# First two key tiles interleaved in one loop, smaller first loads, and the squares of x on GpSimd moved behind the low parts

## The chip, the cores and the metric

The kernel runs on all 8 cores of one Trainium2 chip, each with its own copy of the program and of the inputs. A core has TensorE (PE), VectorE (DVE), ScalarE (ACT), GpSimd (POOL) and SyncE (SP, which here only issues DMAs). The metric is the device time in microseconds of the slowest of the 8 cores. Cores don't talk to each other: every core computes the keys of all 512 tokens again and the output of its own 64 tokens.

## The reference, cut to what matters

```python
h = rms_norm(x, attn_norm)                    # x: 512 x 1024
qa, ka, va, cq, ckv, kr, gates = split(h @ w_in)
ya = diff_attention(rms_norm(qa), rms_norm(ka), va, rel_bias, lam)   # 4 heads x 2 maps of 128
yb = causal_attention(...)                    # 8 heads, from cq and ckv
x = x + (sigmoid(g0) * (ya @ da_proj) + sigmoid(g1) * (yb @ mla_proj)) @ w_out
x = x + peer(rms_norm(x))                     # top 16 experts per head, rows gathered from a table
```

The change touches only the beginning: the first products `x @ w_ka`, from which the keys `ka` come, and the sum of squares of x, from which the norm comes.

## The kernel before, in words

x lies transposed in `ring[0]`, 8 chunks of 128 rows x 512 tokens. A product of full precision is made of three products of rounded numbers: `weights_hi(k)` on ScalarE copies key tile k (128x1024) as its high part into `w_part[k % 2][0]`, and `weights_lo(k)` on VectorE subtracts that from the weights into `w_part[k % 2][1]`. In the same way ScalarE makes the high part of each chunk of x (`x_part[0]`, times a gain, line 810), and VectorE its low part (`x_part[1]`, line 1132). `PASSES` are high x high, high weights x low x, and low weights x high x. `key_product(k)` (line 450) makes 8 chunks x 3 passes = 24 matmuls of 512 columns into `bank[2 + k % 2]`.

Before, `key_product(0)` waits at each chunk for the low part of that chunk of x (semaphore `x_lo`), and `key_product(1)` for the low part of its weights, which VectorE makes after all eight low parts of x. Between the two stand two small products for the position bias (lines 519 and 520), and behind them one of ones with the squares of the core's own tokens (524).

GpSimd squares each chunk of x and adds the squares up (lines 395 and 397: 8 squares, 7 additions), from the time when the chunk lands. When it is through it signals `x_summed`. TensorE waits for that behind `key_product(3)` and sums over partitions (line 529, `sum_mm`). SyncE waits for it too, before it loads a new tile into the ring's slot 0, where x was.

The order of work is written out by hand: each engine runs its own list in program order and waits on semaphores. The ring has 4 slots of 2 MB. Item n of `STREAM` goes to slot n % 4, when item n - 4 has been used (`used`), and SyncE issues the items in order, so that a wait holds back all that stand behind it. Behind the key tiles come `qa0` and `qa1` (query weights), `ka1` (key tiles 4 to 7), `gate0`, `gate1`, `cq`, `ckv` and so on. By hand too is the order of the first loads on SyncE: key tile 0, four pieces of x, three small inputs, key tiles 1 to 3.

At the end of the kernel, 64 rounds of expert rows are gathered by GpSimd's DMAs and multiplied. It begins when the first expert is chosen.

Of the kernel before, what the change touches and what calls it, by code (L numbers as in the profile page):

```python
# [71 lines left out]
STREAM = ([("x", DC * T), ("ka0", DC * T), ("qa0", DC * T), ("qa1", DC * T), ("ka1", DC * T), ("gate0", DC * T),  # L72
# [31 lines left out]
def program(nc, dram, out):  # L104
# [230 lines left out]
    with stack, nc.Block() as block:  # L335
        @block.sync
        def _(sp):

            for n, part in ((1, 0), (0, 0), (0, 1), (0, 2), (0, 3), (1, 1), (1, 2), (1, 3)):
                if (n, part) == (1, 1):  # L340
                    sp.dma_start(hoT[:], dram["x_ownT"][:, :, :]).then_inc(own_in, 16)
                    sp.dma_start(onehot[:], dram["onehot"][:, :]).then_inc(rel_in, 16)
                    sp.dma_start(relb[0:BUCKETS, :], dram["rel_bias"][:, :]).then_inc(rel_in, 16)
                cols = slice(part * SLOT // IN_PARTS, (part + 1) * SLOT // IN_PARTS)
                sp.dma_start(ring[n][:, cols], (dram["xT"], dram["w"][1])[n][:, cols]).then_inc((x_in, ka_in)[n][part], 16)
# [74 lines left out]
        def _(pe):  # L420
# [385 lines left out]
        def _(act):  # L806
# [15 lines left out]
            def weights_hi(k):  # L822
# [228 lines left out]
        def _(dve):  # L1051
# [450 lines left out]
```

## Time and profile before

| what | us |
|---|---|
| time of the kernel before, median of 3 | 440.28 (439.72 to 442.56) |
| time of the profiled execution | 442.15 |
| span of its slowest core (core 7) | 440.3 |
| spans of its other cores | 432.4 to 440.2 |
| busy TensorE / VectorE / ScalarE / GpSimd on core 7 | 335.2 / 212.4 / 145.3 / 84.1 |

The profiled execution took 442.15 us, of which 1.85 us lie outside the span of core 7, and it is 1.87 us longer than the median. All rows below are of core 7, where nothing else is said, and their times count from the start of its span.

### The profile page before, as it was taken

The page shows a single profiled execution, that of the slowest core. Times are in us where ns is not written, and L with a number is a line of the kernel's source. Part 1 is how long each engine was busy: PE and PEld are TensorE (multiplying, and loading weights), DVE is VectorE, ACT ScalarE, POOL GpSimd, SP SyncE. Part 2 cuts the span into 40 slices and gives each one's busy share as a digit, 9 for nine tenths or more (in the row PEclk, how much of TensorE's full clock was granted, in tenths as well). Part 3 has the DMA queues.
Part 4 walks back from the last instruction along what each step waited for, and adds up shares of the span by engine and source line. Part 5 has one row for each costly group of instructions (what it writes and reads, how often), then busy time and mean ns, then how long its engine had stood idle before and what let it go on. Part 6 is the DMA issues. An engine that isn't in the chain of part 4 may idle for free.

```text
span 440.3 us, 4366 instructions; the slowest of 8 cores (432.4 to 440.3 us)
## 1 busy us (share of the span) xinstructions
PE 335.2 (76%) x1550; PEld 162.6 (37%) x1550; DVE 212.4 (48%) x448; ACT 145.3 (33%) x330; POOL 84.1 (19%) x89
## 2 busy tenths in 40 slices
PE   0699999999999999999978541666176566656655
PEld 0367767677555568566545100110010001010100
DVE  1953433223486790021259969536953434334342
ACT  2541542264357744141122423321331212121221
POOL 1991000000000000000006140523152323232200
PEclk9998989899989999988999695755575555555556
DMA  7999975936296498899936999999999999999992
GB/s 165 276 347 337 279 254 172 330 110 204 107 314 235 144 318 301 285 323 347 307 147 223 297 336 342 340 346 340 343 342 325 339 333 342 338 331 354 345 322 121
DMA packets 15672, 125.06 MB, mean 284 GB/s; under 512 B 1791, under 2 KB 1919, under 8 KB 4004
## 3 DMA queue, kind: packets, MB, share of 16 engines
q0 software_dynamic: 9504, 68.16, 45.9%
q1 hardware_dynamic: 5708, 55.39, 38.3%
q10 hardware_dynamic: 440, 1.24, 0.9%
q8 instruction: 12, 0.20, 0.2%
q14 instruction: 8, 0.07, 0.1%
HBM read 124.52 MB, written 0.27 MB: 283 GB/s over the span
## 4 chain that ended last, share of the span: by engine, by line
PE 48%; DMA 33%; DVE 11%; ACT 2%; issue 2%; POOL 2%; SPq 0%; POOLq 0%; ACTq 0%
DMA ring<-in_experts,chosen 31%; PE wide_bank L428 14%; PE wide_bank L450 13%; PE wide_bank L800 4%; PE wide_bank L649 3%; PE wide_bank L457 3%; DVE x_part L1132 3%; DVE region_c L1380 2%; POOL ring L414 2%; DMA ring<-in_xT 2%; PE wide_bank L474 2%; PE wide_bank L657 2%; PE wide_bank L496 1%; PE wide_bank L510 1%; PE wide_bank L494 1%
## 5 line engine op out<-in xcount | busy, mean ns | idle before, releaser
L800 PE MATMUL wide_bank<-ring,region_c 128*64 128x512 f32 x256 | 112.2, 988 | 81.9 <-ACT region_c L810 81.9
L414 POOL DMA_INDIRECT ring<-in_experts,chosen x64 | 60.1, 939 | 315.2 <-DVE chosen L1341 188.2
L1380 DVE CUSTOM_DVE_ANT_0 region_c<-ring,wide_bank 128x1024 f32<-128x1024 f32 x64 | 78.1, 1221 | 86.8 <-DMA ring<-in_experts,chosen 85.4
L800 PEld LDWEIGHTS wide_bank<-ring,region_c 128*64 128x64 f32 x256 | 19.3, 195 | 173.5 <-ACT region_c L810 166.0
L450 PE MATMUL wide_bank<-x_part,w_part 128*128 128x512 f32 x264 | 69.2, 417 | 15.0 <-DVE x_part L1132 14.8
L1042 ACT ACTIVATE region_b<-region_b,small 128x1 f32<-128x1 f32 x64 | 18.8, 293 | 140.3 <-DVE region_b L1380 140.2
L450 PEld LDWEIGHTS wide_bank<-x_part,w_part 128*128 128x128 f32 x264 | 51.1, 199 | 31.5 <-issue 15.5
L1058 DVE TENSOR_TENSOR w_part<-ring,w_part 128x1024 fp32r<-128x1024 f32 x11 | 15.6, 1419 | 46.4 <-ACT w_part L810 46.2
L428 PE MATMUL wide_bank<-ring,hoT 128*64 128x256 f32 x192 | 23.4, 400 | 0.0
L838 ACT ACTIVATE room_a<-wide_bank 128x512 f32<-128x512 f32 x18 | 10.7, 593 | 31.4 <-PE wide_bank L450 25.4
L810 ACT ACTIVATE w_part<-ring 128x1024 fp32r<-128x1024 f32 x11 | 11.6, 1058 | 18.2 <-DMA ring<-in_w 18.1
L428 PEld LDWEIGHTS wide_bank<-ring,hoT 128*64 128x64 f32 x192 | 14.1, 143 | 9.4 <-issue 2.7
L428 PE MATMUL wide_bank<-ring,region_b 128*64 128x256 f32 x128 | 16.0, 396 | 0.7 <-ACT region_b L810 0.6
L649 PE MATMUL wide_bank<-room_e,ring 128*128 128x256 f32 x64 | 14.5, 379 | 0.0
L457 PE MATMUL wide_bank<-ckv_part,uk_part 128*128 128x512 f32 x48 | 13.0, 413 | 0.0
L649 PEld LDWEIGHTS wide_bank<-room_e,ring 128*128 128x128 f32 x64 | 11.8, 190 | 1.4
L1132 DVE SCALAR_TENSOR_TENSOR x_part<-ring,consts,x_part 128x512 fp32r<-128x512 f32 x8 | 11.7, 1535 | 1.2 <-ACT x_part L810 1.2
L810 ACT ACTIVATE region_c<-room_a,region_b 128x64 f32<-128x64 f32 x32 | 11.1, 348 | 2.6 <-DVE room_a L1367 1.6
L428 PE MATMUL wide_bank<-ring,logits 128*64 128x256 f32 x96 | 11.9, 410 | 0.0
L428 PEld LDWEIGHTS wide_bank<-ring,region_b 128*64 128x64 f32 x128 | 9.3, 141 | 6.0 <-issue 1.7
L810 ACT ACTIVATE region_c<-room_e,region_b 128x64 f32<-128x64 f32 x32 | 11.1, 348 | 1.1
L1261 DVE TENSOR_TENSOR logits<-wide_bank,rtotal 128x512 f32<-128x512 f32 x1 | 0.7, 692 | 22.3 <-PE wide_bank L674 22.3
(246 smaller groups left out, 379.6 us busy)
## 6 DMA issues: line engine op xcount, KB each, us to landing
ring<-in_w SPq DMA_DIRECT2D x14, 2048.0 KB, 13.0
ring<-in_w SPq DMA_DIRECT2D x2, 1536.0 KB, 8.6
ring<-in_w SPq DMA_DIRECT2D x2, 1152.0 KB, 6.9
ring<-in_w SPq DMA_DIRECT2D x4, 512.0 KB, 13.5
ring<-in_xT SPq DMA_DIRECT2D x4, 512.0 KB, 10.9
ring<-in_xtok SPq DMA_DIRECT2D x1, 2048.0 KB, 9.8
region_a<-in_w SPq DMA_DIRECT2D x1, 2048.0 KB, 10.6
room_e<-in_w SPq DMA_DIRECT2D x1, 2048.0 KB, 15.5
```

The lines of the kernel that those rows point to most:

```text
L414: nc.gpsimd.indirect_dma_start(pair_rows(i % DEEP), None, dram["experts"][:, :], bass.IndirectOffsetOnAxis(ap=chosen[:, i:i + 1], axis=0)) ...
L428: ins = mm(dest[g * OWN:(g + 1) * OWN, col:col + width], left(c, g), right[c][:, g * width:(g + 1) * width], start=(first and c == order[0 ...
L450: last = mm(dest, w_part[k % 2][a][:, c * P:(c + 1) * P], x_part[b][:, c, :], start=(c == 0 and n == 0), stop=(c == DC - 1 and n == 2))
L457: last = mm(dest, uk_part[a][:, c, col:col + P], ckv_part[b][c], start=(c == 0 and n == 0), stop=(c == RC - 1 and n == 2))
L649: last = mm(dest[:, k * 256:(k + 1) * 256], x_tok[b][:, c * P:(c + 1) * P], weightT[:, b, :], start=(b == 0), stop=(b == TB - 1))
L800: last = mm(bank[7][g * OWN:(g + 1) * OWN, :], weighted_eye[:, i % DIAGS, :], expert_rows(1, i % DEEP)[:, g * HALF:(g + 1) * HALF], start= ...
L810: return nc.scalar.activation(dest, source, ACT.Copy, scale=scale)
L838: nc.scalar.activation(squares[:, n % 4, :], source, ACT.Square).then_inc(k_sq, 1)
L1042: nc.scalar.activation(gelu[:, i:i + 1], dots[:, i:i + 1], ACT.Gelu, scale=small[:, 6:7]).then_inc(gelued, 1)
L1058: v.tensor_tensor(w_part[k % 2][1][:], key_weights(k), w_part[k % 2][0][:].bitcast(F32), ALU.subtract).then_inc(w_lo, 1)
L1132: v.scalar_tensor_tensor(x_part[1][:, c, :], ring[0][:, c * T:(c + 1) * T], gain(G_ATTN + c), x_part[0][:, c, :].bitcast(F32), ALU.mult, A ...
L1380: v.tensor_tensor_reduce(product, expert_rows(0, i % DEEP), h2_rows, 1.0, 0.0, ALU.mult, ALU.add, dots[:, i:i + 1]).then_inc(dotted, 1)
```

## The change: what it does

- One loop, `first_key_products`, takes the place of `key_product(0)` and `key_product(1)`. In step s it does the two products of tile 0 that take only the high part of chunk s of x, then the one with the low part of chunk s - 1, then all three of tile 1 on chunk s - 3. The bias products now stand behind both tiles.
- The high and low parts of tile 0 are made in two halves, and the second half and tile 1 stand between chunks 0, 1 and 2 of x on ScalarE and VectorE.
- The first loads become key tile 0 in two halves of 256 KB, x in five pieces (256, 256, 512, 512, 512 KB), and tile 1 ahead of the third piece of x.
- GpSimd waits for all eight low parts of x before it squares.
- `ka1` and `qa1` change places in the stream, so that `ka1` goes to slot 3 at once and `qa1` waits for slot 0.

```diff
-STREAM = ([("x", DC * T), ("ka0", DC * T), ("qa0", DC * T), ("qa1", DC * T), ("ka1", DC * T), ("gate0", DC * T),
+STREAM = ([("x", DC * T), ("ka0", DC * T), ("qa0", DC * T), ("ka1", DC * T), ("qa1", DC * T), ("gate0", DC * T),
...
-IN_PARTS = 4
+X_PIECES = ((0, 1), (1, 2), (2, 4), (4, 6), (6, 8))
+PIECE_OF = (0, 1, 2, 2, 3, 3, 4, 4)
...
+            load_keys(0, HALF, half_in[0])
+            load_x(0)
+            load_keys(HALF, D, half_in[1])
+            load_x(1)
+            load_keys(D, 2 * D, ka_in[0])
+            for n in range(2, len(X_PIECES)):
+                load_x(n)
+            sp.dma_start(hoT[:], dram["x_ownT"][:, :, :]).then_inc(own_in, 16)
...
+            pool.wait_ge(x_lo, DC)
             for c in range(DC):
-                pool.wait_ge(x_in[c * IN_PARTS // DC], 16)
+                pool.wait_ge(x_in[PIECE_OF[c]], 16)
...
+            def first_key_products():
+                def product(k, c, a, b, start=False, stop=False):
+                    return mm(bank[2 + k], w_part[k][a][:, c * P:(c + 1) * P], x_part[b][:, c, :], start=start, stop=stop)
+
+                for step in range(DC + 3):
+                    if step < DC:
+                        pe.wait_ge(half_hi if step < DC // 2 else w_hi, 1)
+                        pe.wait_ge(x_hi, step + 1)
+                        product(0, step, 0, 0, start=(step == 0))
+                        pe.wait_ge(half_lo if step < DC // 2 else w_lo, 1)
+                        product(0, step, 1, 0)
+                    c = step - 1
+                    if 0 <= c < DC:
+                        pe.wait_ge(x_lo, c + 1)
+                        last = product(0, c, 0, 1, stop=(c == DC - 1))
+                        if c == DC - 1:
+                            last.then_inc(k_mm, 1)
+                    c = step - 3
+                    if c >= 0:
+                        if c == 0:
+                            pe.wait_ge(w_lo, 2)
+                        for n, (a, b) in enumerate(PASSES):
+                            last = product(1, c, a, b, start=(c == 0 and n == 0), stop=(c == DC - 1 and n == 2))
                 last.then_inc(k_mm, 1)
...
-            key_product(0)
+            first_key_products()
...
-            key_product(1)
...
-            weights_hi(0)
+            half_of_first(0, half_hi)
             act.wait_ge(first_in, 16)
             for c in range(DC):
...
                 copy(x_part[0][:, c, :], ring[0][:, c * T:(c + 1) * T], gain(G_ATTN + c)).then_inc(x_hi, 1)
+                if c == 0:
+                    half_of_first(1, w_hi)
+                if c == 1:
+                    weights_hi(1)
```

TensorE at the end of the first two tiles. Before (450 is `key_product`, 519 and 520 the bias, 524 the squares of the own tokens; the first rows are the last chunk of tile 0):

```order
L450 MATMUL wide_bank<-x_part,w_part 128x512 [waits x_lo]
L450 MATMUL wide_bank<-x_part,w_part 128x512 x2
L519 MATMUL wide_bank<-onehot,relb 4x512 [waits filled,rel_in]
L520 MATMUL wide_bank<-onehot,relb 4x64
L450 MATMUL wide_bank<-x_part,w_part 128x512 [waits w_lo]
L450 MATMUL wide_bank<-x_part,w_part 128x512 x23
L524 MATMUL wide_bank<-q_tmp,ones 128x512 [waits filled,own_squared]
```

And now (478 is the new loop, 463 `key_product`, 559, 560 and 563 the same small products; the first row is step 7):

```order
L478 MATMUL wide_bank<-x_part,w_part 128x512 [waits x_hi,w_hi]
L478 MATMUL wide_bank<-x_part,w_part 128x512 [waits w_lo]
L478 MATMUL wide_bank<-x_part,w_part 128x512 [waits x_lo]
L478 MATMUL wide_bank<-x_part,w_part 128x512 x3
L478 MATMUL wide_bank<-x_part,w_part 128x512 [waits x_lo]
L478 MATMUL wide_bank<-x_part,w_part 128x512 x9
L559 MATMUL wide_bank<-onehot,relb 4x512 [waits filled,rel_in]
L560 MATMUL wide_bank<-onehot,relb 4x64
L563 MATMUL wide_bank<-q_tmp,ones 128x512 [waits filled,own_squared]
L463 MATMUL wide_bank<-x_part,w_part 128x512 [waits w_lo,k_out]
```

Tile 1, 24 matmuls behind the bias before, is now spread over steps 3 to 10, and 10 matmuls stand behind the last wait for x.

VectorE at the same place, where it makes the low parts. Before (1058 is `weights_lo`, 1132 the low parts of x):

```order
L1125 TENSOR_TENSOR lam<-consts 128x1
L1058 TENSOR_TENSOR w_part<-ring,w_part 128x1024 [waits dve_inner,w_hi]
L1132 SCALAR_TENSOR_TENSOR x_part<-ring,consts,x_part 128x512 [waits x_hi] x8
L1058 TENSOR_TENSOR w_part<-ring,w_part 128x1024 [waits w_hi] x3
L1138 TENSOR_REDUCE rinv_own<-wide_bank 128x64 [waits own_mm]
```

And now (1178 is a half of tile 0, 1184 a chunk of x, 1104 `weights_lo`):

```order
L1178 TENSOR_TENSOR w_part<-ring,w_part 128x512 [waits dve_inner,half_hi]
L1184 SCALAR_TENSOR_TENSOR x_part<-ring,consts,x_part 128x512 [waits x_hi]
L1178 TENSOR_TENSOR w_part<-ring,w_part 128x512 [waits w_hi]
L1184 SCALAR_TENSOR_TENSOR x_part<-ring,consts,x_part 128x512 [waits x_hi]
L1104 TENSOR_TENSOR w_part<-ring,w_part 128x1024 [waits w_hi]
L1184 SCALAR_TENSOR_TENSOR x_part<-ring,consts,x_part 128x512 [waits x_hi] x6
L1104 TENSOR_TENSOR w_part<-ring,w_part 128x1024 [waits w_hi] x2
L1194 TENSOR_REDUCE rinv_own<-wide_bank 128x64 [waits own_mm]
```

The low part of tile 1 stood behind eight chunks of x and stands now behind two.

SyncE's DMAs from the start. Before:

```order
L345 DMA ring<-in_w 128x1024
L345 DMA ring<-in_xT 128x1024 x4
L341 DMA hoT<-in_x_ownT 128x512
L342 DMA onehot<-in_onehot 33x576
L343 DMA relb<-in_rel_bias 32x4
L345 DMA ring<-in_w 128x1024 x3
L353 DMA ring<-in_w 128x4096 x2
L353 DMA ring<-in_w 128x4096 [waits x_summed,x_lo]
L353 DMA ring<-in_w 128x4096 [waits w_lo]
```

And now:

```order
L346 DMA ring<-in_w 128x512
L343 DMA ring<-in_xT 128x512
L346 DMA ring<-in_w 128x512
L343 DMA ring<-in_xT 128x512
L346 DMA ring<-in_w 128x1024
L343 DMA ring<-in_xT 128x1024 x3
L355 DMA hoT<-in_x_ownT 128x512
L356 DMA onehot<-in_onehot 33x576
L357 DMA relb<-in_rel_bias 32x4
L346 DMA ring<-in_w 128x1024 x2
L367 DMA ring<-in_w 128x4096 x2
L367 DMA ring<-in_w 128x4096 [waits x_summed,x_lo]
```

The load that waits for `x_summed` was `ka1` and is now `qa1`. 512 KB more, tile 1, are ahead of the last piece of x.

## Rows read from the trace of the kernel before

**Rows 1.** The chain of waits, in order of time: start us, us, what.

```profile
1.18 9.30 DMA ring<-in_xT
...
11.33 11.75 DVE x_part L1132 x8
23.08 2.23 DVE w_part L1058
25.35 5.74 PE wide_bank L450 x24
...
31.95 6.13 PE wide_bank L450 x24
...
45.00 0.86 PE wide_bank L529 x2
...
91.50 5.66 PE wide_bank L450 x24
...
232.25 0.98 POOL ring L414
```

**Rows 2.** Busy time per stretch: PE, PEld, DVE, ACT, POOL, granted clock, DMA, GB/s.

```profile
25.00:31.00 6.00, 5.82 (x28) 4.68 (x26) 2.58 (x2) 1.89 (x4) 5.69 (x5) 1.00 1.00 350
31.00:38.00 7.00, 7.00 (x27) 5.16 (x25) 3.70 (x12) 2.90 (x6) 3.16 (x3) 0.87 1.02 356
...
160.00:217.00 57.00, 57.00 (x398) 38.74 (x396) 10.76 (x21) 15.42 (x36) 0.00 (x0) 0.95 0.93 315
```

**Rows 3.** ScalarE in order of time, with the waits that the loads end.

```profile
13.60 1.34 ACT L810 ACTIVATE x_part<-ring,consts 128x512 fp32r<-128x512 f32 x2 [0.35 <-DMA ring<-in_xT]
15.66 0.72 ACT L810 ACTIVATE x_part<-ring,consts 128x512 fp32r<-128x512 f32 x1 [0.72 <-DMA ring<-in_xT]
...
20.67 1.06 ACT L810 ACTIVATE w_part<-ring 128x1024 fp32r<-128x1024 f32 x1 [3.67 <-DMA ring<-in_w]
...
24.21 0.60 ACT L838 ACTIVATE room_a<-wide_bank 128x512 f32<-128x512 f32 x1 [1.96 <-PE wide_bank L450]
...
79.75 1.06 ACT L810 ACTIVATE w_part<-ring 128x1024 fp32r<-128x1024 f32 x1 [1.59 <-DMA ring<-in_w]
```

**Rows 4.** VectorE in order of time.

```profile
26.36 2.29 DVE L1058 TENSOR_TENSOR w_part<-ring,w_part 128x1024 fp32r<-128x1024 f32 x1 [1.06 <-ACT w_part L810]
33.30 1.23 DVE L1058 TENSOR_TENSOR w_part<-ring,w_part 128x1024 fp32r<-128x1024 f32 x1 [4.64 <-ACT w_part L810]
...
52.20 0.69 DVE L1067 SCALAR_TENSOR_TENSOR region_c<-wide_bank,room_a 128x512 f32<-128x512 f32 x1 [0.33 <-DVEq L1150]
```

**Rows 5.** GpSimd in order of time.

```profile
10.63 1.03 POOL L395 TENSOR_TENSOR x_sum<-ring 128x512 f32<-128x512 f32 x1 [9.12 <-DMA ring<-in_xT]
...
27.65 1.90 POOL L395 TENSOR_TENSOR x_sq<-ring 128x512 f32<-128x512 f32 x1
...
31.00 1.04 POOL L395 TENSOR_TENSOR x_sq<-ring 128x512 f32<-128x512 f32 x1
32.11 1.30 POOL L397 TENSOR_TENSOR x_sum<-x_sum,x_sq 128x512 f32<-128x512 f32 x1
```

**Rows 6.** TensorE's first matmuls: ns min/median/max, first and last start.

```profile
L450 PE MATMUL wide_bank<-x_part,w_part x2: 628/696/764, 12.4 to 12.9; 128*128 128x512 f32 x2
...
L450 PE MATMUL wide_bank<-x_part,w_part x4: 395/450/608, 16.4 to 17.4; 128*128 128x512 f32 x4
...
L450 PE MATMUL wide_bank<-x_part,w_part x3: 393/397/501, 18.5 to 19.1; 128*128 128x512 f32 x3
```

**Rows 7.** TensorE in order of time.

```profile
24.04 1.02 PE L519 MATMUL wide_bank<-onehot,relb 33*4 33x512 f32 x2
...
56.58 4.38 PE L428 MATMUL wide_bank<-ring,hoT 128*64 128x256 f32 x32
```

**Rows 8.** Ring loads issued at 9.65 and 33.5 us: KB, us to landing.

```profile
ring<-in_w SPq DMA_DIRECT2D x1, 2048.0 KB, 23.0
...
ring<-in_w SPq DMA_DIRECT2D x1, 2048.0 KB, 13.4
```

More of the change, by code:

```diff
@@ L230, in program @@
     w_in = [sem(f"w_in{r}") for r in range(RING)]
-    x_in, ka_in = [sem(f"x_in{c}") for c in range(IN_PARTS)], [sem(f"ka_in{c}") for c in range(IN_PARTS)]
+    x_in, ka_in = [sem(f"x_in{c}") for c in range(len(X_PIECES))], [sem(f"ka_in{k}") for k in range(1, 4)]
+    half_in, half_hi, half_lo = [sem(f"half_in{k}") for k in range(2)], sem("half_hi"), sem("half_lo")
     first_in, consts_in, own_in, turns_in, rel_in, row_out, bias_in, keys_in, uv_in, mla0_in, stored = (sem(n) for n in (
@@ L337, in _, with load_x, load_keys @@
         def _(sp):
[L339 to L345, printed above, removed]
+            def load_x(n):
+                cols = slice(X_PIECES[n][0] * T, X_PIECES[n][1] * T)
+                sp.dma_start(ring[0][:, cols], dram["xT"][:, cols]).then_inc(x_in[n], 16)
+            def load_keys(a, b, signal):
+                sp.dma_start(ring[1][:, a:b], dram["w"][1][:, a:b]).then_inc(signal, 16)
+            load_keys(0, HALF, half_in[0])
[6 more added lines that the diff above has]
+            sp.dma_start(hoT[:], dram["x_ownT"][:, :, :]).then_inc(own_in, 16)
+            sp.dma_start(onehot[:], dram["onehot"][:, :]).then_inc(rel_in, 16)
+            sp.dma_start(relb[0:BUCKETS, :], dram["rel_bias"][:, :]).then_inc(rel_in, 16)
+            for k in range(2, 4):
+                load_keys(k * D, (k + 1) * D, ka_in[k - 1])
             for n, (name, width) in enumerate(STREAM):
@@ L446, in key_product @@
                     for c in range(DC):
-                        if k == 0:
-                            pe.wait_ge(x_lo, c + 1)
                         for n, (a, b) in enumerate(PASSES):
@@ L458, in key_product @@
                                       start=(c == 0 and n == 0), stop=(c == RC - 1 and n == 2))
+                last.then_inc(k_mm, 1)
[14 more added lines that the diff above has]
+                        if c == DC - 1:
+                            last.then_inc(k_mm, 1)
+                    c = step - 3
[4 more added lines that the diff above has]
+                            last = product(1, c, a, b, start=(c == 0 and n == 0), stop=(c == DC - 1 and n == 2))
                 last.then_inc(k_mm, 1)
@@ L826, in weights_hi @@
                 if k < 4:
-                    act.wait_ge(ka_in[k], 16)
+                    act.wait_ge(ka_in[k - 1], 16)
                 if k >= 2:
@@ L1127, in _, with half_of_first @@
             dve.sem_inc(gained, 1)
-            weights_lo(0)
+            def half_of_first(h, high, signal):
+                dve.wait_ge(high, 1)
+                cols = slice(h * HALF, (h + 1) * HALF)
+                v.tensor_tensor(w_part[0][1][:, cols], key_weights(0)[:, cols], w_part[0][0][:, cols].bitcast(F32),
+                                ALU.subtract).then_inc(signal, 1)
+            half_of_first(0, half_hi, half_lo)
             for c in range(DC):
@@ L1133, in _ @@
                                        x_part[0][:, c, :].bitcast(F32), ALU.mult, ALU.subtract).then_inc(x_lo, 1)
-            for k in range(1, 4):
+                if c == 0:
+                    half_of_first(1, w_hi, w_lo)
+                if c == 1:
+                    weights_lo(1)
+            for k in range(2, 4):
                 weights_lo(k)
@@ L1447 @@
     none = [np.zeros((P, 0), np.float32)]
-    stream = (none + [np.concatenate(ka[:4], axis=1)] + slots(by_map(w_qa, DA_DIM), 2, 2)
-              + [np.concatenate(ka[4:], axis=1)] + gate[:2] + slots(w_cq, 1, 1) + [np.concatenate(ckv, axis=1)]
+    qa = slots(by_map(w_qa, DA_DIM), 2, 2)
+    stream = (none + [np.concatenate(ka[:4], axis=1)] + qa[:1] + [np.concatenate(ka[4:], axis=1)] + qa[1:] + gate[:2] + slots(w_cq, 1, 1) + [np.concatenate(ckv, axis=1)]
               + gate[2:3] + uq + gate[3:] + slots(ukv[:, :, :NOPE].reshape(KV_RANK, -1), 1, 1) + none
```

6 lines of the change are left out of this document (4 added, 2 removed).

## Prediction

> **What bounds the kernel now.** I read the chain of waits first [rows 1]. Up to 25.35 us it is not TensorE: x lands, ScalarE makes one high part, and then VectorE makes eight low parts of x in 11.75 us and the low part of tile 1 in 2.23 us. From 25.35 us on the chain is TensorE. Then I read the busy times by stretch [rows 2]: TensorE is busy for 7.00 us of the 7 from 31 us on and for 57.00 of the 57 up to 217 us, and so it is in the stretches between. Behind that come the choice of experts and their rows. So what TensorE starts earlier at 45.00 us [rows 1] should reach the end whole, if no load or other engine becomes late. The point to forecast is when `sum_mm`, line 529, can start, since all behind it hangs on TensorE.
>
> **When the data come.** The loads end waits of ScalarE at 13.60 us (2.0 MB sent so far), 15.66 (2.5 MB) and 20.67 (some 3.3 MB with the small inputs) [rows 3]; the first piece of x, 1.0 MB, landed at 10.5 (1.18 + 9.30) [rows 1]. If arrival goes by bytes sent, the new order gives chunk 1 of x at 10.5, tile 1 at 12, chunks 2 and 3 at 13.6, 4 and 5 at 15.7. The last 0.5 MB of x cost between 2.0 us (the step before) and 3.1 us (5.0 us for the 0.8 MB after): 17.7 to 18.8, I take 18.4, nearer the row that comes next in the queue. That smaller pieces cost something of their own the trace does not show; the 2 us that the sum has in hand (below) cover a delay of the last piece up to about that.
>
> **VectorE.** A low part of x takes 1.47 us on average now (11.75 / 8) with GpSimd at work beside it, and a like instruction 0.69 us alone; `weights_lo` takes 2.29 us beside GpSimd and 1.23 alone [rows 1, 4]. Since GpSimd now waits for the last low part, these take 0.69. The work before the last x (two halves at about 0.7, tile 1 at 1.23) hides in the waits for x. The last low part is ready at 18.4 + 1.34 (ScalarE's two copies, rows 3) + 0.7 = 20.5 us, where it was 23.08 us. The 14 us of VectorE leave the chain.
>
> **TensorE, first two tiles.** Matmuls of 512 columns took 628 ns or more at 12.4 us and 393 ns from 16.4 to 18.5 us on [rows 6]; tile 1's 24 matmuls in 5.74 us make 0.24 us each [rows 1], at 2.4 GHz. At the halved clock, 1.2 GHz, each costs about 0.43 us, 512 columns at that clock. It was slow for about 4 us (12.4 to 16.4). In the new loop steps 0 and 1 are 2 and 3 matmuls with long pauses for x. Step 2 starts at 14.3 us (13.6 + 0.7) and from then on there is always work: 3 matmuls in step 2, 6 in each of steps 3 to 7, and 10 behind the last wait, 43 in all. I assume that the first 4 us of this dense part run at the halved clock, since the engine waited before it. Then 9 matmuls end at 18.2 us and the other 34 take 34 x 0.24 = 8.2 us: both tiles end at 26.4 us, where they ended at 31.1 us (25.35 + 5.74). With all at the full clock it would be 24.6 us. The steps wait for nothing else: x7's high part is there at 19.7 us, its low part at 20.5 us, and the engine reaches step 7 at about 22.5 us. That is the 2 us in hand.
>
> By the Trainium skill, page "TensorE: Matmul & The Clock Gate", Part 1: The HAM clock gate, the halved clock is the rest state, sustained activity releases it and idleness brings it back. That rule speaks against a loop that begins in drips: by it the sum would be 26.4 us or later, and by the rows at 0.24 us throughout 24.6 us.
>
> **What is late next.** Tile 2 uses the weight buffer of tile 0. Tile 0 ends nine matmuls before the end of the loop, at 26.4 - 2.2 = 24.2 us. From there ScalarE evacuates it, makes the high part of tile 2, and VectorE its low part. In the trace that took from 24.1 us (the wait that ends at 24.21, rows 3) to 28.65 us (26.36 + 2.29, rows 4), 4.6 us: low part at 28.8 us. VectorE has GpSimd beside it here in both cases. On TensorE the bias products (1.1 us: line 519's 1.02 us [rows 7] with a short one overlapping its end), hidden before behind VectorE's 2.23 us, are now on the path, and the own squares' 0.86 us (25.35 + 5.74 to 31.95, rows 1): 26.4 + 1.1 + 0.9 = 28.4 us. So tile 2 starts at 28.8 us, not at 31.95 us [rows 1]: it waits 0.4 us for its low part. From there to `sum_mm` it was 13.05 us (31.95 to 45.00), and is the same: **41.9 us**. Tile 3's low part follows by the same steps at about 33 us and is wanted at 36.
>
> **GpSimd.** It starts at 20.5 us instead of 10.63. The last pair of square and sum, undisturbed, took 1.04 + 1.30 and two gaps of 0.07, 2.5 us [rows 5], so seven pairs and the first square are 18.6 us. A square that met VectorE's `weights_lo` at 26.36 us [rows 4] took 0.87 us more (1.90 against 1.04, rows 5): twice that, for tiles 2 and 3, and the own norm's short instructions some 0.3: 20.6 us. It ends at 41.1 us, 0.8 us before TensorE asks. It ended at 33.4 us (32.11 + 1.30) and had 11 us in hand. With the whole 22.8 us of before (10.63 to 33.41) it is 43.3 us.
>
> **The ring.** SyncE issues `qa1` now when GpSimd is through, at 41.1 us. The load that waited there before, issued at 33.5 us, took 13.4 us to land [rows 8] beside GpSimd's loads of the bias. TensorE wants `qa1` 11.6 us after `sum_mm` (56.58 against 45.00) [rows 1, 7], at 53.5 us, 12.4 us after its issue. At 13.4 us it would stand 1.0 us; the load before it was only issued 24 us earlier and took 23.0 (the 9.65 us of rows 8, with one more 2 MB load behind it), so part of the 13.4 us was a queue that will be empty now. I take nothing, and 1.0 us as the other bound. `cq` now waits for the use of `ka1`, and `ckv` lands behind it: it landed at 79.75 us [rows 3], would land some 5 us later behind 1.5 MB more, needs 2.3 us on ScalarE and VectorE, and TensorE wants it at 91.50 us [rows 1], so some 4 us are left. The bias row's loads leave GpSimd 8 us later and are wanted only at the scores, far behind.
>
> **Sum.** 45.0 - 41.9 = 3.1 us. The profiled execution would be 442.15 - 3.1 = 439.0 us. It lay 1.87 us above the median, so for the median I take 440.28 - 3.1 = **437.2 us**, 0.7% faster. The measurement of this kernel can't tell less than 1%, 4.4 us, from no change.
>
> **Rivals.**
>
> *GpSimd becomes the bound.* If its 15 instructions take the 22.8 us of before and the last x lands at 18.8 us (low part at 20.9), `sum_mm` starts at 43.7 us: 1.3 us gained, 439.0 us. For it speaks that VectorE's and GpSimd's instructions stretch each other in every row where they meet; against it that only two long ones of VectorE are left to meet. Chance 0.2.
>
> *The clock is full from the start of the dense part.* Then both tiles end at 24.6 us, tile 2 starts at 27.0, TensorE asks for the sum at 40.1 us, and GpSimd, at 41.1 or with the earlier x at 40.4, decides: 3.9 to 4.6 us gained, 436.4 to 435.7 us. For it: the sparse matmuls from 18.5 us on kept the fast clock [rows 6]. Against: here the pauses are at the very start. Chance 0.17.
>
> *The lower granted clock comes earlier too.* It was 1.00 from 25 to 31 us, and 0.87 from 31 to 38 us, after tile 1 had begun to run densely [rows 2]. Now the dense part begins 10 us earlier, and a stretch of 5.74 us that ran at 1.00 may run at 0.87 (5.74 / 0.87 - 5.74 = 0.9 us more): 2.2 us gained, 438.1 us. Against it: part of it may then be over earlier. Chance 0.13. The same page and part of the Trainium skill names a limiter to 13/16 of the clock when three cores of a die run dense matmuls; by it this would happen, and cost 1.3 us for the same stretch (an estimate from its figure).
>
> *`qa1` is late, and the kernel slower.* One place: TensorE before line 428's second use. It costs what the landing exceeds 12.4 us from issue; it eats the whole gain at 15.5 us, and at 20 us TensorE stands 7.6 us, which makes the kernel 4.5 us slower than before, 444.8 us. Speaking for it: the first large load of the stream took 23.0 us [rows 8], in a full queue; against it: at 41 us the queue is nearly empty. Chance 0.06.
>
> *It doesn't do what it says.* Smaller pieces land no earlier, or each costs so much that the last x comes 3 us later (its low part at 23.5 us): then GpSimd ends at 44.1 us and the gain is 0.9 us, 439.4 us. Chance 0.07.
>
> **How the numbers follow.** The forecast has the remaining 0.37. Its own range, with 1.0 us for `qa1` and 0.5 us either way for the end phase, is 436.5 to 438.8. The full clock reaches to 435.7 and the medians scatter by about 0.5 us: lower end 435.0. At the top GpSimd, the clock and the late pieces reach 439.4, with scatter 440.2. Outside lie most of the late `qa1` and the tails. Faster by over 1% needs 4.4 us: the better half of the full clock and a tail of the forecast, 0.18. Slower by over 1% is the worst of `qa1` and a surprise in the gather, 0.04. Within 1%: 0.78.
>
> **What would show it.** VectorE's line 1184 at 0.7 us each; matmuls of line 478 at 628 ns up to about 18 us; both tiles ended at 26.4 us; `x_summed` at 41.1 us and TensorE without a wait for it; no wait for `qa1`; the first expert's gather 3 us earlier than 232.25 us. It is wrong if TensorE waits at `sum_mm` or before `qa1`, if the fast clock comes much earlier or later, or if the start of the gather moves and the end does not.

## The result, and the profile after

The changed kernel took 437.09 us (median of 8 runs, 436.18 to 439.58), the kernel before, measured beside it, 442.5 us (8 runs, 439.72 to 443.75). The ratio is 0.9897 with an interval of 0.9871 to 0.9922: 1.0% faster. The forecast for the median was 437.2 us. That time was met, but not by the forecast's difference: from 440.28 us it promised 3.1 us, and here stand 5.4 us against a kernel before that measured 442.5 us. Measured once more, the same two kernels gave 438.49 and 440.72 us, 0.9939 (0.9917 to 0.9962), which is 2.7 us with 1.7 to 3.7 us around it. The section on the two kernels again has the rest. About half of the kernels below, the kernel before among them, had a few executions of 458 us and more with a lower granted clock on one die; the medians hold them (four of 12 in before_gp_late, whose other eight have a median of 438.3 us), and the ratios leave them out.

The profiled execution took 436.27 us. Core 7 is again the slowest, with a span of 434.2 us; the others have 428.0 to 433.0 us. The first lines of its page, with the granted clock of 40 slices:

```profile
span 434.2 us, 4377 instructions; the slowest of 8 cores (428.0 to 434.2 us)
...
PE 332.1 (76%) x1550; PEld 162.4 (37%) x1550; DVE 208.8 (48%) x449; ACT 145.6 (34%) x331; POOL 81.8 (19%) x89
...
PEclk9999999999999999989997896755585555555556
...
PE 52%; DMA 29%; DVE 11%; issue 3%; ACT 3%; SPq 1%; POOL 0%; POOLq 0%; DVEq 0%; ACTq 0%
```

The chain of waits on core 7, in the columns of [rows 1]:

```profile
4.59 11.72 DMA ring<-in_xT
16.33 0.73 ACT x_part L849
...
17.20 11.79 PE wide_bank L478 x43
28.99 0.95 PE wide_bank L559 x2
29.94 0.11 PE wide_bank L560 x2
30.05 1.05 PE wide_bank L563 x2
31.10 5.46 PE wide_bank L463 x24
36.57 1.01 PE wide_bank L514 x4
37.58 5.67 PE wide_bank L463 x24
43.25 0.86 PE wide_bank L568 x2
```

VectorE's 14 us of [rows 1] are gone from it. The chain now goes from the load of x straight to the 43 dense matmuls of the new loop. `sum_mm` (568 now) starts at 43.25 us instead of 45.00.

TensorE's own rows show the two drips and then the dense part:

```profile
9.37 1.19 PE L478 MATMUL wide_bank<-x_part,w_part 128*128 128x512 f32 x2 [9.37 <-ACT x_part L849]
10.94 1.62 PE L478 MATMUL wide_bank<-x_part,w_part 128*128 128x512 f32 x3 [0.39 <-ACT x_part L849]
17.20 11.79 PE L478 MATMUL wide_bank<-x_part,w_part 128*128 128x512 f32 x43 [4.64 <-ACT x_part L849]
```

Line 478 alone in short stretches (busy PE with its count, PEld, granted clock, DMA):

```profile
17.20:19.20 2.00, 2.00 (x5) 1.61 (x6) 1.00 1.02 286
19.20:21.20 2.00, 2.00 (x7) 1.57 (x6) 1.00 1.13 364
21.20:23.20 2.00, 2.00 (x11) 1.63 (x10) 1.00 1.00 338
```

The first 5 matmuls take 2 us, 0.40 us each, the lower of TensorE's two clock levels; the row for the next 2 us counts 7, and the one after it 11. The whole 43 took 11.79 us, where 43 at the 0.24 us of [rows 1] would be 10.3 us.

ScalarE, with the waits that the loads end:

```profile
13.69 1.06 ACT L849 ACTIVATE w_part<-ring 128x1024 fp32r<-128x1024 f32 x1 [2.89 <-DMA ring<-in_w]
16.33 2.67 ACT L849 ACTIVATE x_part<-ring,consts 128x512 fp32r<-128x512 f32 x4 [1.59 <-DMA ring<-in_xT]
19.71 0.72 ACT L849 ACTIVATE x_part<-ring,consts 128x512 fp32r<-128x512 f32 x1 [0.70 <-DMA ring<-in_xT]
```

The load of 2.0 MB in all ended a wait at 16.33 us, against 13.60 us in [rows 3] for the same number of bytes.

VectorE and GpSimd, from where they work beside each other:

```profile
17.09 2.75 DVE L1184 SCALAR_TENSOR_TENSOR x_part<-ring,consts,x_part 128x512 fp32r<-128x512 f32 x4 [1.09 <-ACT x_part L849]
20.46 1.42 DVE L1184 SCALAR_TENSOR_TENSOR x_part<-ring,consts,x_part 128x512 fp32r<-128x512 f32 x2 [0.62 <-ACT x_part L849]
...
38.62 4.53 DVE L1198 SCALAR_TENSOR_TENSOR hoT<-hoT,consts,rinv_own 128x64 f32<-128x64 f32 x8
```

```profile
22.02 1.03 POOL L410 TENSOR_TENSOR x_sum<-ring 128x512 f32<-128x512 f32 x1 [20.51 <-DVE x_part L1184]
...
29.23 2.33 POOL L412 TENSOR_TENSOR x_sum<-x_sum,x_sq 128x512 f32<-128x512 f32 x1
...
41.13 1.35 POOL L412 TENSOR_TENSOR x_sum<-x_sum,x_sq 128x512 f32<-128x512 f32 x1
```

The low parts cost 0.69 us each (2.75 / 4), against 1.47 us before. GpSimd worked from 22.02 to 42.48 us, 20.46 us, and was through 0.8 us before TensorE asked (43.25). Busy times by stretch, in the columns of [rows 2]:

```profile
25.00:31.00 6.00, 6.00 (x25) 3.77 (x24) 1.23 (x1) 2.81 (x5) 5.69 (x5) 1.00 0.98 344
31.00:38.00 7.00, 7.00 (x31) 4.91 (x30) 3.55 (x5) 3.95 (x8) 6.61 (x6) 1.00 0.72 295
38.00:45.00 7.00, 7.00 (x36) 5.03 (x36) 6.26 (x10) 2.79 (x5) 5.72 (x6) 1.00 0.10 20
45.00:56.00 11.00, 11.00 (x72) 7.59 (x70) 4.12 (x6) 6.36 (x11) 0.00 (x0) 1.00 0.95 297
```

The DMAs stand nearly still from 38 to 45 us (share 0.10), because every load that is left waits for `x_summed`. TensorE does not notice: it is busy for all of each stretch. `qa1` was in time.

**One core is not the kernel.** Core 7 gains 1.75 us at `sum_mm`, but the mean over the cores goes from 44.05 to 41.08 us. Three cores reach it at 38.5 to 39.7 us, core 7 and core 4 at 43.1. On core 5, of the same execution, the same two loads ended waits 3.8 and 5.2 us earlier:

```profile
9.85 1.06 ACT L849 ACTIVATE w_part<-ring 128x1024 fp32r<-128x1024 f32 x1 [1.20 <-DMA ring<-in_w]
11.12 1.34 ACT L849 ACTIVATE x_part<-ring,consts 128x512 fp32r<-128x512 f32 x2 [0.21 <-DMA ring<-in_xT]
```

There the dense part runs from 11.99 to 24.25 us (12.26 us). Which cores are late differs from run to run.

The granted clock differs between the cores too. It was 1.00 on core 7 in all four stretches above, but on cores 0 to 3 it was 0.86 to 0.89 from 25 to 31 us. Core 0:

```profile
25.00:31.00 6.00, 6.00 (x22) 3.47 (x21) 1.23 (x1) 3.16 (x6) 5.69 (x5) 0.89 1.01 355
```

### The profile page after: what moved, and what is told of

It reads as the page before. It is cut to its first block, busy times and chain, and to the rows that moved or that the text cites. A ratio compares the mean times of both kernels' runs of the same rounds, so it can differ in the third digit from the quotient of the medians.

```text
span 434.2 us, 4377 instructions; the slowest of 8 cores (428.0 to 434.2 us)
## 1 busy us (share of the span) xinstructions
PE 332.1 (76%) x1550; PEld 162.4 (37%) x1550; DVE 208.8 (48%) x449; ACT 145.6 (34%) x331; POOL 81.8 (19%) x89
## 4 chain that ended last, share of the span: by engine, by line
PE 52%; DMA 29%; DVE 11%; issue 3%; ACT 3%; SPq 1%; POOL 0%; POOLq 0%; DVEq 0%; ACTq 0%
DMA ring<-in_experts,chosen 26%; PE wide_bank L443 15%; PE wide_bank L463 12%; PE wide_bank L839 4%; DVE region_c L1436 4%; PE wide_bank L688 3%; PE wide_bank L470 3%; PE wide_bank L478 3%; DMA ring<-in_xT 3%; PE wide_bank L514 2%; PE wide_bank L696 2%; PE wide_bank L536 1%; PE wide_bank L550 1%; PE wide_bank L534 1%; PE wide_bank L529 1%
## 5 line engine op out<-in xcount | busy, mean ns | idle before, releaser
L463 PE MATMUL wide_bank<-x_part,w_part 128*128 128x512 f32 x216 | 51.9, 396 | 0.0
L1104 DVE TENSOR_TENSOR w_part<-ring,w_part 128x1024 fp32r<-128x1024 f32 x10 | 12.7, 1266 | 44.8 <-ACT w_part L849 44.8
L478 PE MATMUL wide_bank<-x_part,w_part 128*128 128x512 f32 x48 | 14.6, 465 | 14.4 <-ACT x_part L849 14.4
L443 PE MATMUL wide_bank<-ring,hoT 128*64 128x256 f32 x192 | 21.9, 381 | 0.0
L849 ACT ACTIVATE w_part<-ring 128x1024 fp32r<-128x1024 f32 (+1 forms) x12 | 11.8, 987 | 15.2 <-DMA ring<-in_w 15.2
L470 PE MATMUL wide_bank<-ckv_part,uk_part 128*128 128x512 f32 x48 | 12.7, 407 | 0.0
L849 ACT ACTIVATE region_c<-room_a,region_b 128x64 f32<-128x64 f32 x32 | 11.1, 348 | 1.3 <-DVE room_a L1423 0.3
L849 ACT ACTIVATE region_c<-room_e,region_b 128x64 f32<-128x64 f32 x32 | 11.1, 348 | 1.0
## 6 DMA issues: line engine op xcount, KB each, us to landing
ring<-in_w SPq DMA_DIRECT2D x14, 2048.0 KB, 13.7
region_a<-in_w SPq DMA_DIRECT2D x1, 2048.0 KB, 10.3
ring<-in_w SPq DMA_DIRECT2D x3, 512.0 KB, 11.1
```

Source lines behind the costliest of these rows:

```text
L443: ins = mm(dest[g * OWN:(g + 1) * OWN, col:col + width], left(c, g), right[c][:, g * width:(g + 1) * width], start=(first and c == order[0 ...
L478: return mm(bank[2 + k], w_part[k][a][:, c * P:(c + 1) * P], x_part[b][:, c, :], start=start, stop=stop)
L849: return nc.scalar.activation(dest, source, ACT.Copy, scale=scale)
L1104: v.tensor_tensor(w_part[k % 2][1][:], key_weights(k), w_part[k % 2][0][:].bitcast(F32), ALU.subtract).then_inc(w_lo, 1)
```

## The experiments

The table gives the mean over the 8 cores of when both tiles are through (the start of the squares of the own tokens), of `x_summed`, of `sum_mm` and of the first gather, and in brackets the latest core.

| kernel | us | ratio (interval) | tiles | `x_summed` | `sum_mm` | gather |
|---|---|---|---|---|---|---|
| before_again | 440.09 | 0.9992 (0.9969, 1.0016) | 30.25 | 32.73 | 43.28 (44.23) | 219.59 (221.89) |
| after_again | 438.49 | 0.9939 (0.9917, 0.9962) | 27.84 | 40.05 | 41.13 (43.84) | 217.33 (219.63) |
| after_gp_early | 438.25 | 0.9929 (0.9901, 0.9957) | 28.80 | 32.47 | 42.08 (43.37) | 218.46 (220.42) |
| after_old_stream | 447.43 | 1.0145 (1.0115, 1.0174) | 28.09 | 39.78 | 41.39 | 226.57 |
| before_gp_late | 439.20 | 0.9949 (0.9925, 0.9972) | 27.08 | 38.27 | 40.11 (43.47) | 216.50 (219.24) |
| before_exchange_only | 439.78 | 0.9967 (0.9952, 0.9982) | 30.13 | 32.60 | 43.16 (44.08) | 219.31 (220.55) |
| gp_late_tile1_first | 438.31 | 0.9933 (0.9912, 0.9954) | 27.56 | 38.03 | 40.67 (43.29) | 216.88 (219.07) |
| after_tile2_twice | 444.29 | 1.0078 (1.0056, 1.0101) | 27.95 | 39.97 | 46.65 (48.41) | 222.86 (225.57) |
| after_tile1_later | 439.46 | 0.9970 (0.9947, 0.9993) | 28.35 | 40.43 | 41.55 (44.12) | 217.80 (219.95) |
| gp_early_warm | 438.69 | 0.9955 (0.9939, 0.9972) | 28.13 | 32.17 | 41.43 (44.16) | 217.64 (219.94) |
| gp_early_warm_tile1_later | 440.80 | 0.9980 (0.9958, 1.0002) | 29.85 | 31.27 | 42.96 (46.27) | 219.25 (222.06) |
| gp_late_warm | 437.41 | 0.9925 (0.9908, 0.9942) | 27.25 | 38.12 | 40.28 (43.09) | 216.68 (218.88) |

The runs came from three chips, each with its own runs of the kernel before (medians 440.72, 440.87 and 441.12 us), so kernels from different chips are compared by their ratios.

### The two kernels again

No edit. before_again:

> The kernel before once more, for its granted clock. In its first profile TensorE was granted 0.95 to 1.00 from 31 to 160 us on the eight cores, and the kernels with the late GpSimd or the new loop 1.00 on nearly all. If the lower clock belongs to the kernel before, it shows again; if it was chance, the eight cores have 1.00 here and the gather starts 2 to 3 us earlier than in the first profile.

after_again:

> The changed kernel once more, as the yardstick of its neighbours and for the granted clock. In its first profile TensorE was granted 1.00 from 31 to 160 us, where the kernel before had 0.81 to 1.00. If the higher clock belongs to the change, it shows again on most cores, and the time is 4 to 5 us under before. If it was chance, the clock is mixed as before, sum_mm still starts 2 to 4 us earlier, and the time is about 3 us under before.

The kernel before had a granted clock of 1.00 from 31 to 160 us on every core here, where its first profile had 0.97 as the mean. There, `sum_mm` to gather took 180.7 us; in before_again it took 176.3 us, in after_again 176.2 us. From the first gather to the end it was 215.9 and 215.8 us. So with the clock equal, nothing that TensorE gains in front is given back: 2.15 us at `sum_mm`, 2.26 us at the gather, 2.7 us (1.7 to 3.7) in the time. The lower clock in the first profile of before belongs to that execution, and with it some of the first 5.4 us.

### Does a shift at `sum_mm` reach the end whole?

```diff
+            pe.wait_ge(w_lo, 3)
+            pe.wait_ge(*evacuated(0))
+            for c in range(DC):
+                for n, (a, b) in enumerate(PASSES):
+                    mm(bank[2], w_part[0][a][:, c * P:(c + 1) * P], x_part[b][:, c, :],
+                       start=(c == 0 and n == 0), stop=(c == DC - 1 and n == 2))
```

The 24 matmuls of tile 2 are done twice.

> The changed kernel with the 24 matmuls of tile 2 done twice (the first result is overwritten), 5.7 us more TensorE work ahead of sum_mm. It measures how much of a shift of TensorE at 40 us reaches the end. If all of it, 438.5 + 5.7 = 444.2 us. If the gather of the experts gives back or takes a part (the profiles show the gather starting 6 us earlier, for 3 us of time), 441 to 442 us.

`sum_mm` came 5.5 us later in the mean, the gather 5.5 us, and the time 5.8 us by the medians (444.29 against 438.49 us), 6.1 us by the ratios, with some 1.4 us around it. Within that, the slope is 1.

### GpSimd early in the new loop

```diff
-            pool.wait_ge(x_lo, DC)
```

> The changed kernel without GpSimd's wait for the low parts: it squares as x lands. Theory A (the loop and the order of loads bring the gain; the low parts have slack in the new loop, since TensorE is then the bound): the low parts take about 1.5 us each and the last is there at some 26 us, just when step 8 asks; GpSimd ends at about 36 us, both tiles within 0.5 us of the changed kernel, time within 1 us of it. Theory B (the gain is that GpSimd no longer stretches VectorE): TensorE waits for low parts again, both tiles end 2 to 3 us later, and most of the gain is lost.

No difference in the time that can be measured: 0.9929 against 0.9939 on the same chip. In the mean of the cores the first two tiles, `sum_mm` and the gather come 1.0 to 1.1 us later, but not on the latest core (`sum_mm` at 43.37 and 43.84 us). VectorE's low parts are slow again:

```profile
13.91 9.51 DVE L1183 SCALAR_TENSOR_TENSOR x_part<-ring,consts,x_part 128x512 fp32r<-128x512 f32 x6
```

That is 1.59 us each, yet the loop on this core (7) ran its 43 matmuls in 12.30 us, hardly more than 11.79 us. VectorE is now beside the matmuls, not ahead of them.

### GpSimd late without the new loop

```diff
+            pool.wait_ge(x_lo, DC)
```

This goes into the kernel before, with `ka1` and `qa1` exchanged.

> The kernel before with only GpSimd's wait for all low parts and the exchange of ka1 and qa1: old loads, old products one after the other. Theory B: low parts take 0.7 us, tile 1's low part is ready at about 23 us instead of 25.3 and both tiles end at 28.8 us, as in the changed kernel (28.99): the same time as the changed kernel. Theory A: without the loop TensorE does tile 1 only after tile 0 and ends 31 us as before: most of the gain is missing.

These two edits give 0.9949 (0.9925 to 0.9972), nearly the whole gain. The new loop and the late GpSimd are two remedies for one stretch of 12 us on VectorE; each takes it off the path, and with either in place the other adds nothing to the time that can be measured. Not all of the 0.9949 is GpSimd's: the exchange alone gives 0.9967, as shown below. What is left depends on when tile 1 lands. Core 0, where it was early, and core 1, where it was late:

```profile
10.26 7.53 PE L451 MATMUL wide_bank<-x_part,w_part 128*128 128x512 f32 x24 [10.26 <-DVE x_part L1133]
...
18.78 5.76 PE L451 MATMUL wide_bank<-x_part,w_part 128*128 128x512 f32 x24
```

```profile
12.34 8.00 PE L451 MATMUL wide_bank<-x_part,w_part 128*128 128x512 f32 x24 [12.34 <-DVE x_part L1133]
20.26 1.02 PE L520 MATMUL wide_bank<-onehot,relb 33*4 33x512 f32 x2
...
23.23 7.37 PE L451 MATMUL wide_bank<-x_part,w_part 128*128 128x512 f32 x24 [1.84 <-DVE w_part L1059]
```

On core 1 TensorE stood 1.84 us, and then the same 24 matmuls took 7.37 us instead of 5.76. It pays twice for the late tile.

### Tile 1 ahead of the small inputs

```diff
-                if (n, part) == (1, 1):
+                if (n, part) == (1, 2):
...
             key_product(0)
+            key_product(1)
...
-            key_product(1)
```

In before_gp_late, tile 1's load goes ahead of the three small inputs, and the bias products behind tile 1.

> The kernel before with GpSimd late and ka1 and qa1 exchanged, as in before_gp_late, and tile 1's load right behind x, ahead of the three small inputs, with the bias products behind tile 1. No interleaving. In before_gp_late half of the cores waited 2 us for tile 1's load (ScalarE at 20.55 us) and then ran it at the slow clock (7.2 to 7.4 us against 5.74). If the arrival of tile 1 is what is left, all cores start tile 1 by 19 to 20 us at the fast clock, both tiles end at 24.5 to 26 us, the slowest cores' sum_mm starts 2 to 3 us earlier than in before_gp_late, and the time is 1 to 3 us under the changed kernel. If the start no longer reaches the end, the time is that of the changed kernel.

0.9933 (0.9912 to 0.9954): like the others, and not the 1 to 3 us under the change that were expected. Tile 1 is still late: on cores 3 and 5 TensorE stood 2.18 and 2.34 us for it, and its 24 matmuls took 7.35 and 7.37 us. The latest `sum_mm` is at 43.29 us instead of 43.47.

### The exchange of `ka1` and `qa1`, taken out and alone

```diff
-STREAM = (... ("ka1", DC * T), ("qa1", DC * T), ...
+STREAM = (... ("qa1", DC * T), ("ka1", DC * T), ...
```

> The changed kernel with qa1 ahead of ka1 in the stream, as before. ka1 then waits for GpSimd's sum at 42.5 us. If the exchange is needed because GpSimd is late, ka1 lands at 51 to 55 us, ScalarE and VectorE need 2.3 us for tile 4, and TensorE waits 5 to 9 us before tile 4: 441 to 446 us, as slow as before or slower. If the ring has slack, no difference.

It is 9 us slower than after_again. Core 3, ScalarE:

```profile
53.16 1.06 ACT L849 ACTIVATE w_part<-ring 128x1024 fp32r<-128x1024 f32 x1 [13.88 <-DMA ring<-in_w]
```

TensorE:

```profile
48.67 0.38 PE L575 MATMUL wide_bank<-lam,ones 128*128 128x2 f32 x2
55.62 8.08 PE L463 MATMUL wide_bank<-x_part,w_part 128*128 128x512 f32 x24 [6.57 <-DVE w_part L1104]
```

And its busy times by stretch, in the columns of [rows 2]:

```profile
45.00:56.00 11.00, 4.43 (x36) 2.92 (x36) 1.23 (x1) 2.84 (x4) 0.00 (x0) 0.90 0.98 301
56.00:62.00 6.00, 6.00 (x18) 4.68 (x18) 3.90 (x5) 3.90 (x8) 0.00 (x0) 0.61 1.01 293
```

TensorE stood 6.57 us for tile 4, and the granted clock of the stretch behind that was 0.61, where it is near the lower of the two levels: 24 matmuls in 8.08 us instead of 5.74. With GpSimd late the exchange is a condition, not an extra.

The exchange alone, in the kernel before:

```diff
-STREAM = (... ("qa1", DC * T), ("ka1", DC * T), ...
+STREAM = (... ("ka1", DC * T), ("qa1", DC * T), ...
```

> The kernel before with ka1 and qa1 exchanged in the stream and nothing else. The forecast held that ka1, which waited for slot 0 before, was in time: then the exchange is worth nothing by itself, 0 +- 0.5 us (440 to 441 us), and the gain of the version with GpSimd late and the exchange (2.7 us) is all GpSimd's. Rival: the earlier ka1 removes a wait or lower clock at tile 4, 1 to 2 us faster.

The 440 to 441 us were wrong: 0.9967 (0.9952 to 0.9982), 1.3 to 1.5 us faster. Tiles and `sum_mm` have not moved, so it is behind them. In before_again, core 3, the one with the longest span, shows what it can be, first ScalarE's wait:

```profile
48.33 1.06 ACT L810 ACTIVATE w_part<-ring 128x1024 fp32r<-128x1024 f32 x1 [9.42 <-DMA ring<-in_w]
```

Then TensorE's:

```profile
50.79 5.72 PE L450 MATMUL wide_bank<-x_part,w_part 128*128 128x512 f32 x24 [1.63 <-DVE w_part L1058]
```

`ka1` landed at 48.3 us on this core, and TensorE stood 1.63 us for it; on the other seven its landing ended ScalarE's wait at 43.0 to 46.3 us, and TensorE waited for none of them. With the exchange no core has such a wait, and the latest gather starts at 220.55 us instead of 221.89. In the first profile of before, though, no core waited for `ka1` (its landing ended ScalarE's waits at 43.2 to 46.9 us), so the wait is seen in one of two executions, and that it makes the 1.3 us is not shown.

The exchange alone is thus about half of the change's 2.7 us. In the mean of the cores the loop and the late GpSimd start `sum_mm` 1.1 to 3.1 us earlier than this run (42.08 to 40.11 against 43.16 us), but the latest gather only 0.1 to 1.3 us (220.42 to 219.24 against 220.55), and the intervals of after_again, after_gp_early and before_gp_late overlap the one here. Clear of it, on the same chip, is only gp_late_warm below, which has the late GpSimd and short matmuls besides.

### Tile 1 behind the third piece of x

```diff
+            load_x(2)
             load_keys(D, 2 * D, ka_in[0])
-            for n in range(2, len(X_PIECES)):
+            for n in range(3, len(X_PIECES)):
...
-                for step in range(DC + 3):
+                for step in range(DC + 5):
...
-                    c = step - 3
+                    c = step - 5
```

> The changed kernel with tile 1 loaded behind chunks 2 and 3 of x instead of ahead of them, its parts made behind chunk 3, and tile 1's products five steps behind instead of three. TensorE stood 4.6 us at step 2 for x (17.20 us) in the changed kernel. If that wait is the step of the sum that was too short, step 2 starts 1.5 to 3 us earlier, both tiles end at 26.5 to 27.5 us instead of 29, and GpSimd's sum (starting with the last low part, unchanged at 22) takes over at 42 us: at most 1 us gained. If not, no difference.

0.9970 (0.9947 to 0.9993), no better than the change. On core 7 the matmuls began earlier, and in drips again:

```profile
14.03 2.90 PE L479 MATMUL wide_bank<-x_part,w_part 128*128 128x512 f32 x6 [1.94 <-ACT x_part L850]
18.88 10.20 PE L479 MATMUL wide_bank<-x_part,w_part 128*128 128x512 f32 x37 [1.95 <-ACT x_part L850]
```

Six matmuls took 2.90 us, 0.48 us each; the work done earlier was done at half the clock.

### Can the clock be brought up before x is there?

```diff
+                pe.wait_ge(filled, 3)
                 for step in range(DC + 3):
+                    for _ in range((24, 4, 8)[step] if step < 3 else 0):
+                        mm(bank[0][:, 0:P], ones[:], ones[:], start=True, stop=True)
```

In after_gp_early.

> The new loop with GpSimd as before the change (it squares x as it lands), and with short matmuls of ones against ones (128 columns, results thrown away) in front of step 0 (24), step 1 (4) and step 2 (8), which keep TensorE busy while it waits for x. In the loop without them the 43 dense matmuls took about 12 us, some 4 us of it at half the clock; all at 0.24 us would be 10.4 us. Theory A, the half clock at the start of the dense part costs 1.6 to 2 us and earlier activity removes it: sum_mm starts 1.5 to 2 us earlier (mean of the cores about 40.2 us instead of 42.08), the time is 1.5 to 2 us under the 438.25 us of the version without the warm-up, about 436.5 us. Rival B, VectorE's stretched low parts or x bound the loop anyway: no difference, 438.0 to 438.5 us. Rival C, the short matmuls stand in the way when x lands: 0.5 to 1 us slower.

The same lines with tile 1 later:

> As the version before in this list, but with key tile 1 loaded behind chunks 2 and 3 of x and used five steps behind instead of three, so that the dense part can begin when the 512 KB of chunks 2 and 3 land. Without the warm-up this order (with GpSimd late) took 439.46 us, since the earlier matmuls ran at half the clock. Theory A: with the clock up, the earlier x is worth something, and the time is 0.5 to 1 us under that of the version with tile 1 ahead, about 436.0 us. Rival B: the low part of tile 1, now behind four chunks of x, is late, and the time is 0.5 to 1 us over it.

In before_gp_late, with 32 and 4 such matmuls:

> The kernel before with GpSimd's squares behind the low parts and ka1 and qa1 exchanged, and with short matmuls of ones in front of tile 0 (32) and in front of tile 1 (4). On the cores where tile 1 landed late, TensorE stood about 2 us between the tiles and the 24 matmuls of tile 1 took 7.2 to 7.4 us instead of 5.74. Theory A, the clock falls back because TensorE stands: with some work in between it stays up, tile 1 takes 5.8 us on all cores, the slowest core's sum_mm starts 1 to 1.5 us earlier (42.0 to 42.5 us instead of 43.47), and the time is 1 to 1.5 us under 439.2 us. Rival B: four short matmuls are too few to keep it, and tile 1 keeps its 7.3 us on these cores, 439.2 us. Rival C: on the other cores GpSimd is now the bound and the gain stays under 0.5 us.

gp_early_warm on core 5, where x was early, and on core 1, where it was late:

```profile
11.19 1.95 PE L482 MATMUL wide_bank<-ones 128*128 128x128 f32 x16
13.41 1.40 PE L477 MATMUL wide_bank<-x_part,w_part 128*128 128x512 f32 x5 [0.28 <-ACT x_part L851]
15.10 7.47 PE L477 MATMUL wide_bank<-x_part,w_part 128*128 128x512 f32 x28 [0.30 <-DVE x_part L1186]
23.08 2.56 PE L477 MATMUL wide_bank<-x_part,w_part 128*128 128x512 f32 x10 [0.51 <-DVE x_part L1186]
```

```profile
11.26 1.95 PE L482 MATMUL wide_bank<-ones 128*128 128x128 f32 x16
17.06 11.62 PE L477 MATMUL wide_bank<-x_part,w_part 128*128 128x512 f32 x43 [3.86 <-ACT x_part L851]
```

On core 5 the clock is up in the dense part from its start (5 matmuls in 1.40 us, then 28 in 7.47, 0.27 us each), and now the waits are for VectorE's low parts. On core 1 TensorE stood 3.86 us, and the 43 matmuls took 11.62 us as without the short ones. Since the slow cores set the time, it does not move: 0.9955 (0.9939 to 0.9972). With tile 1 later it is worse, 0.9980. gp_late_warm shows the same: tile 0's 24 matmuls fell to 5.73 us on core 2 (7.4 to 8.6 us on every core of before_gp_late), but on core 1 TensorE then waited for tile 1, 2.69 us:

```profile
18.75 1.16 PE L518 MATMUL wide_bank<-ones 128*128 128x128 f32 x8
22.60 7.38 PE L451 MATMUL wide_bank<-x_part,w_part 128*128 128x512 f32 x24 [2.69 <-DVE w_part L1066]
```

Its 0.9925 (0.9908 to 0.9942) is the lowest ratio in the table, but its interval overlaps those of after_again, after_gp_early and gp_late_tile1_first. No version was shown to beat the change.

## Why the prediction came out as it did

**What bounds it** (right). The time follows TensorE's start of `sum_mm` with a slope of 1 (after_tile2_twice), and nothing behind it gives the gain back. The sign to look for was misread, though: the 232.25 us of [rows 1] are the second gather of core 7. Its first one moved from 226.93 to 221.56 us, by 5.4 us and not by 3.

**When the data come** (wrong, the first step that failed). "Arrival goes by bytes sent" gave chunks 2 and 3 at 13.6 us and tile 1 at 12; on core 7 they ended waits at 16.33 and 13.69 us. The last x came at 19.71 instead of 18.4. But the cores differ: ScalarE began on chunk 2 between 11.1 us (core 5) and 16.3 us (core 7), at 13.7 us in the mean of the eight, and at 13.8 us in after_again. So the bytes gave the mean of the cores, and the step failed in taking one core's landing times for the kernel's. Why core 7 got the same 2.0 MB 2.7 us later is open: the smaller pieces were not tried apart from their order.

**VectorE** (right). 0.69 us a low part. The last was ready at 21.88 us, not 20.5, all of it the later x.

**TensorE, the first two tiles** (size right, place wrong). 43 dense matmuls were given 12.1 us and took 11.79 us on core 7 (11.5 to 12.7 us on the others). They ended at 28.99 instead of 26.4 us, by the later start (17.20 instead of 14.3). The rule of the Trainium skill's page "TensorE: Matmul & The Clock Gate", Part 1: The HAM clock gate, that sustained activity raises the clock and idleness brings it back, is borne out by the drips here (three matmuls in 1.62 us) and by tile 1 in before_gp_late (5.76 us on core 0, and 7.37 us on core 1, where TensorE had stood 1.84 us).

**What is late next** (right in size, one term wrong). From the end of the loop to tile 2 it took 2.1 us (28.99 to 31.10), forecast 2.4. The wait of 0.4 us for tile 2's low part was not there: from the end of tile 0 it took 3.4 us to that low part (27.05 to 30.43), not 4.6, because this time it was GpSimd's addition that stretched (2.33 us) and not VectorE's `weights_lo` (1.23 us). From there to `sum_mm` it was 12.15 us, forecast 13.05, since the stretch of 31 to 38 us ran at 1.00 and not at the 0.87 of [rows 2].

**The rival of an earlier lower clock** (half of it came). On core 7 the granted clock was 1.00 from 25 to 56 us. On cores 0 to 3 of the same execution it was 0.86 to 0.89 from 25 to 31 us, where the kernel before had 1.00, which costs each some 0.7 us (6 us times 0.11 to 0.14); from 31 to 56 us it was 1.00 again, with TensorE busy throughout. The limiter that the Trainium skill's same page and part names takes a whole die to 13/16 of the clock once three of its cores run dense matmuls, and holds it there while the load lasts. The level agrees (0.81 on core 0 from 27 to 29 us), the length does not, and in after_again every core read 1.00 from 12 to 200 us.

**GpSimd** (right in length). 20.46 us, forecast 20.6; it ended at 42.48 instead of 41.1, by the later x. The 0.8 us in hand were there. Without it late, the time would have been the same (after_gp_early).

**The ring** (half right). `qa1` cost nothing, as taken. But the exchange was costed only as a risk. It is worth 1.3 to 1.5 us by itself (before_exchange_only; 0.8 to 2.1 by the interval), about half of the whole gain. The likely reason is the late `ka1` on the slowest core of before_again, seen in one execution of two; the forecast looked at core 7 only, where it was in time. It was also the condition for the late GpSimd, worth 9 us.

**The other rivals.** The full clock from the start of the dense part did not come (11.79 us against 10.3), and even where it did (core 5 of gp_early_warm) the late cores set the time. That the pieces land no earlier came true by half: 1.3 us for the last one, where that rival had 3.

**The sum.** 3.1 us was forecast, 1.75 us is what core 7 shows at `sum_mm`, 3.0 us the mean of the cores in the first pair of profiles and 2.15 us in the second. The measured differences are 5.4 and 2.7 us. The first lies just beyond the 1% for which the forecast had a chance of 0.18, the second within it. That 437.2 us stands so near to 437.09 us is partly luck: the later loads (2.6 us for core 7) were paid back by the clock of the stretches behind (0.9 us up to `sum_mm`, 2.8 us in the mean up to the gather) against the first profile.

## What to carry to other kernels

When a kernel runs on 8 cores that load the same data, read the landing times on all of them before costing a change at the start: the slowest core sets the time, and a load that is just in time on one is 1.6 us late on another. Two remedies for the same wait don't add up; try each alone, and try alone what was added only to make room for them. Where TensorE must wait in the first 20 us anyway, an earlier start in drips buys little, since it then computes at half the clock.

## What the runs showed of the hardware

- A stand of 1.84 us (core 1 of before_gp_late) was followed by 24 matmuls in 7.37 us instead of 5.74; one of 1.15 us (core 0 of gp_late_tile1_first) by 5.74 us. The length of the stand alone does not decide it: in gp_late_warm one of 1.57 us was followed by 7.23 us (core 7), one of 1.59 us by 5.78 us (core 3).
- The granted clock column shows such a fall in mid-run (0.64 for the first 2.8 us after the stand of 1.84 us), but read 1.00 for the first two microseconds of the new loop's dense part, where 5 matmuls took 2.0 us. At the start of a kernel it takes the matmuls' durations to tell.
- An addition on GpSimd beside VectorE's `weights_lo` took 2.33 us instead of 1.29; eight short instructions of the own norm on VectorE beside GpSimd took 4.53 us, where they took 1.66 us without it.
- From the first gather to the end it takes 212.3 and 212.7 us in the mean of the cores in the first two profiles and 215.2 to 216.5 us in the other twelve, whatever stands in front of it.
